# Two gate projections ahead of the last inverse transform in a hybrid encoder block

**Profile.** One profiled execution on the slowest core, in us unless ns is written; L12 is line 12 of the kernel. 1 busy time (PEld: TensorE's weight loads), 2 busy tenths in 40 slices (PEclk: granted clock), 3 DMA queues, 4 the chain that ended last, 5 costly groups with the idle time before them and its releaser, 6 DMA issues.

```text
span 972.2 us, 15704 instructions; the slowest of 8 cores (969.1 to 972.2 us)
## 1 busy us (share of the span) xinstructions
PE 930.0 (96%) x5588; PEld 538.2 (55%) x5628; DVE 670.8 (69%) x819; ACT 430.0 (44%) x649; POOL 68.9 (7%) x107
## 2 busy tenths in 40 slices
PE   4599999999999999999999999998999999999997
PEld 1455787544687644478754468773444444444443
DVE  3888699979689988969997969999111121111477
ACT  5887535338633536753533873352211112111243
POOL 1000000000000000000000000000000002333200
PEclk9799999999999999999999999999999999999999
DMA  8773220763411286221076421129962225031197
GB/s 267 165 155 61 66 66 2 199 148 97 72 46 43 81 201 148 43 66 52 16 181 156 107 50 44 44 65 227 225 199 44 44 46 128 1 52 36 53 293 262
DMA packets 34624, 103.28 MB, mean 106 GB/s; under 512 B 3246, under 2 KB 6062, under 8 KB 32499
## 3 DMA queue, kind: packets, MB, share of 16 engines
q1 hardware_dynamic: 21651, 78.67, 26.5%
q0 software_dynamic: 12896, 23.60, 16.3%
HBM read 109.06 MB, written 15.73 MB: 128 GB/s over the span
## 4 chain that ended last, share of the span: by engine, by line
PE 86%; DVE 5%; issue 4%; ACT 3%; DMA 1%; DVEq 0%; SPq 0%; ACTq 0%
PE ps L506 84%; PE ps L596 1%; DMA s_PW<-zT 1%; DVE s_AR L1341 1%; ACT s_AR L903 1%; PE ps L733 1%; DVE s_HT L1296 0%; PE ps L739 0%; DVE s_AR L1486 0%; ACT s_AR L1027 0%; PE ps L518 0%; PE ps L637 0%; PE ps L532 0%; ACT s_AR L970 0%; DVE s_AR L1477 0%
## 5 line engine op out<-in xcount | busy, mean ns | idle before, releaser
L506 PE MATMUL ps<-s_AR 128*128 128x256 bf16 (+1 forms) x2286 | 347.3, 308 | 4.7 <-DVE s_AR L1486 2.7
L506 PEld LDWEIGHTS ps<-s_AR 128*128 128x128 bf16 x2304 | 225.1, 98 | 115.9 <-issue 7.2
L506 PE MATMUL ps<-s_HT,s_AR 128*128 128x512 bf16 (+1 forms) x1056 | 233.9, 374 | 1.5 <-DVE s_AR L1535 1.1
L506 PE MATMUL ps<-s_HT,s_PW 128*128 128x512 bf16 x768 | 170.3, 379 | 0.0
L506 PEld LDWEIGHTS ps<-s_HT,s_AR 128*128 128x128 bf16 x1056 | 103.6, 98 | 119.9 <-issue 2.2
L506 PEld LDWEIGHTS ps<-s_HT,s_PW 128*128 128x128 bf16 x768 | 75.1, 98 | 85.3
L1341 DVE SCALAR_TENSOR_TENSOR s_AR<-s_AR,s_par 128x1536 f32<-128x1536 f32 x80 | 99.1, 1280 | 4.2 <-ACT s_AR L1004 2.1
L1543 DVE TENSOR_TENSOR s_AR<-ps,s_AR 128x512 bf16<-128x512 f32 x32 | 22.1, 692 | 89.6 <-PE ps L506 89.6
L1550 DVE TENSOR_TENSOR s_AR<-ps,s_AR 128x512 f32<-128x512 f32 x32 | 22.1, 692 | 88.4 <-PE ps L506 88.4
L1193 ACT ACTIVATE s_AR<-ps,s_par 128x512 f32<-128x512 f32 x32 | 22.0, 687 | 88.6 <-DVE s_AR L1550 78.3
L506 PE MATMUL ps<-s_PW,s_AR 128*128 128x512 bf16 x246 | 58.8, 379 | 0.5
(11 more groups left out here) (127 smaller groups left out, 1000.0 us busy)
## 6 DMA issues: line engine op xcount, KB each, us to landing
s_AR<-ftab SPq DMA_DIRECT2D x32, 512.0 KB, 3.8
s_AR<-itab SPq DMA_DIRECT2D x16, 1024.0 KB, 9.3
s_AR<-x_tiles SPq DMA_DIRECT2D x16, 512.0 KB, 13.5
s_PW<-x SPq DMA_DIRECT2D x16, 512.0 KB, 7.0
out<-s_PW SPq DMA_DIRECT2D x15, 512.0 KB, 5.5
s_PW<-w_in POOLq DMA_DIRECT2D x12, 512.0 KB, 9.7
s_AR<-w_in POOLq DMA_DIRECT2D x8, 512.0 KB, 11.1
yhs<-s_AR SPq DMA_DIRECT2D x4, 1024.0 KB, 6.6
```

The costliest lines, as they stand in the source:

```text
L506: last = e.matmul(out, lhsT=l, rhs=r, start=(start and i == 0), stop=(stop and i == len(pairs) - 1))
```

**Timings so far.**

| | us |
|---|---|
| time, median of 3 runs | 974.57 (973.17 to 1100.58) |
| profiled execution, its own time | 973.75 |
| span of its slowest core | 972.2 |
| TensorE busy | 930.0 (96%) |
| VectorE busy | 670.8 (69%) |
| ScalarE busy | 430.0 (44%) |
| GpSimd busy | 68.9 (7%) |

**Reference program.**

```python
h = rms_norm(x, g_norm[l])
proj = h @ w_in[l] + b_in[l]
gates = jax.nn.sigmoid(proj[..., o4:].reshape(B, L, N_BRANCHES, D))
...
v = bidir_long_conv(v * x1, k_fwd, k_bwd, hyena_d[l])
y_h = v * x0 * jax.nn.silu(hy_z)
out_h = y_h @ w_hyena_out[l]
y_p = multiscale_pool_mixer(pl_in, pool_w[l], pool_b[l], pool_scale[l]) * jax.nn.silu(pl_z)
out_p = y_p @ w_pool_out[l]
merged = gates[..., 0, :] * out_h + gates[..., 1, :] * out_p
x = x + merged @ w_out[l]
return rms_norm(x, g_final)
```

**Modification.**

`gate_p(0)` and `gate_p(1)` run between `pool_out(3)` and `inverse(3)`. Since they fill banks 1 and 3, the inverse of quarter 3 takes the banks in the order 0, 2, 4, 5, 6, 7, 1, 3, and its last two groups wait for the sigmoids that empty 1 and 3. Gates 2 to 5 wait for one emptied inverse bank each in place of all. ScalarE may run the first two sigmoids before the inverse is through; their buffers (`tms`) move to where no inverse table lies. The first slab is loaded in two pieces, its first 128 columns with a semaphore of their own. The third and fourth slabs are issued once the parked pool results have landed.

```diff
--- before.py
+++ after.py
@@ -172,7 +172,7 @@
         ld_xt = [sem("ld_xt%d" % k) for k in range(4)]
         st_out = [sem("st_out%d" % k) for k in range(4)]
 
-        st_half = sem("st_half")
+        st_half, ld_wg = sem("st_half"), sem("ld_wg")
         st_d = sem("st_d")
 
         eps_ok, x_sq, x_sd, x_std, x_rstd, x_nd, x_na, x_tr, h_ok, h_oa = (
@@ -281,7 +281,7 @@
             return bank(4 + r if cc == 0 and w == (q > 0) else r)
 
         def ybank(q, s):
-            return bank((s + 4) % 8 if q < 3 else s)
+            return bank((s + 4) % 8 if q < 3 else (0, 2, 4, 5, 6, 7, 1, 3)[s])
 
 
         def filt_t(s, neg, ch):
@@ -388,10 +388,10 @@
             return AR[:, lo:lo + 2048]
 
         def tms(n):
-            return arf(A_FT + (n % 4) * 1024, 512)
+            return arf(A_FT + ((n % 4 + 4) % 6) * 1024, 512)
 
         def tmt(n):
-            return arf(A_FT + 4096 + (n % 2) * 1024, 512)
+            return arf(A_FT + 2048 + (n % 2) * 1024, 512)
 
         gfb = arf(A_K + 16384, 1024)
         junk5 = AR[:, A_K + 18432:A_K + 19456]
@@ -674,8 +674,10 @@
                             e.wait_ge(ly, 16 * (q + 1))
                         if cc == 0:
                             e.wait_ge(ld_it[r], 16 * (q + 1))
-                        if q == 3 and s >= 4:
-                            e.wait_ge(p_sz, 24 + (8, 5, 6, 7)[s - 4])
+                        if q == 3 and 2 <= s < 6:
+                            e.wait_ge(p_sz, 24 + (8, 5, 6, 7)[s - 2])
+                        elif q == 3 and s >= 6:
+                            e.wait_ge(g_sg, s - 5)
                         elif q < 3 and s < 4:
 
                             e.wait_ge(p_sz, 8 * q + (8, 5, 6, 7)[s])
@@ -751,6 +753,24 @@
                     else:
                         e.wait_ge(p_sz, n - 3)
                     group(pbank(k), [(wz[:, dl, j, :], hTr[:, j, r]) for j in range(8)]).then_inc(p_z, 1)
+
+            def gate_p(n):
+                half, dcl, tb = n // 16, n // 4 % 4, n % 4
+                if n == 0:
+                    e.wait_ge(ld_wg, 16)
+                if n in (4, 16):
+                    e.wait_ge(ld_ws[2 * half], 16)
+                if n == 0:
+                    e.wait_ge(l1s, 32)
+                    e.wait_ge(kx_s, 16)
+                if n in (2, 3):
+                    e.wait_ge(i_yh, 24 + 2 * n)
+                if n in (4, 5):
+                    e.wait_ge(i_yh, 27 + n)
+                if n >= 4:
+                    e.wait_ge(g_sg, n - 3)
+                group(bank(2 * (n % 4) + 1), [(ws3(2 * half)[:, dcl, j, :], hTr[:, j, tb])
+                                              for j in range(8)]).then_inc(g_g, 1)
 
             for fs in range(6):
                 filt(fs)
@@ -798,20 +818,11 @@
                 pool_out(q, range(8))
                 if q < 3:
                     u_proj(q + 1, 0, 0)
+                else:
+                    gate_p(0)
+                    gate_p(1)
                 inverse(q)
 
-
-            def gate_p(n):
-                half, dcl, tb = n // 16, n // 4 % 4, n % 4
-                if n % 16 == 0:
-                    e.wait_ge(ld_ws[2 * half], 16)
-                if n == 0:
-                    e.wait_ge(i_yh, 32)
-                    e.wait_ge(p_yp, 32)
-                if n >= 4:
-                    e.wait_ge(g_sg, n - 3)
-                group(bank(2 * (n % 4) + 1), [(ws3(2 * half)[:, dcl, j, :], hTr[:, j, tb])
-                                              for j in range(8)]).then_inc(g_g, 1)
 
             def out_p(n):
                 half, dcl, tb = n // 16, n // 4 % 4, n % 4
@@ -848,7 +859,7 @@
                 group(bank(2 * (n % 4)), [(ws3(5 + 2 * half)[:, dcl, j, :], yh[:, j, tb * 512:(tb + 1) * 512])
                                           for j in range(8)]).then_inc(h_o, 1)
 
-            for n in range(4):
+            for n in range(2, 4):
                 gate_p(n)
             for n in range(32):
                 if n + 4 < 32:
@@ -1177,8 +1188,11 @@
                 pool_gate(q, range(8))
                 if q < 3:
                     u_evac(q + 1, 0, 0)
-            e.wait_ge(i_y, 32)
             for n in range(32):
+                if n == 0:
+                    e.wait_ge(f_s, 48)
+                if n == 2:
+                    e.wait_ge(i_y, 32)
                 e.wait_ge(g_g, n + 1)
                 if n >= 4:
                     e.wait_ge(g_m1, n - 3)
@@ -1587,9 +1601,16 @@
                     e.wait_ge(x_c0, 8)
                 elif i < 4:
                     e.wait_ge(ly, 64)
+                    if i == 2:
+                        e.wait_ge(ld_yp, 32)
                 else:
                     ws_done(e, i - 4)
-                e.dma_start(out=ws(i).rearrange("p (b k) -> p b k", b=4), in_=ws_src[i]).then_inc(ld_ws[i], 16)
+                if i == 0:
+                    e.dma_start(out=ws(0)[:, 0:1024], in_=ws_src[0][:, 0, :]).then_inc(ld_wg, 16)
+                    e.dma_start(out=ws(0)[:, 1024:4096].rearrange("p (b k) -> p b k", b=3),
+                                in_=ws_src[0][:, 1:4, :]).then_inc(ld_ws[0], 16)
+                else:
+                    e.dma_start(out=ws(i).rearrange("p (b k) -> p b k", b=4), in_=ws_src[i]).then_inc(ld_ws[i], 16)
 
             def load_pool_in(q):
                 e.dma_start(out=wl, in_=wpt_v[:, 2 * q:2 + 2 * q, :]).then_inc(ld_wl, 16)
```

**Predicted.** TensorE was taken to bound the kernel where the change acts. Idle 2.7 us and 1.05 us plus 1.4 us of lower clock sum to 5.2 us off the end: 969.5 us predicted, range 967.0 to 973.5.

**Effect.** New time over old: 0.9951, so close to no change.

The kernel after takes 969.87 us (median of 5, 969.11 to 970.27); the kernel before takes 974.57 us. The ratio is 0.9951, 95% interval [0.9937, 0.9965]: 4.7 us less (3.4 to 6.1 by the interval), well clear of the noise and far inside 2%.

What follows compares the result with a forecast made beforehand.

Steps and rivals of the forecast that it cites:

- the clock term: Quarter 3's inverse: granted clock 0.83 around the idle time, 15.45 us against 14.1 us; about 1.4 us lost, expected to go.
- the price of loading without a hold: Parked results before the first pool output group: if they do not land some us sooner, 2 to 4 us go.
- The 2.7 us in front of the inverse: After quarter 3's last pool gate: TensorE's 2.69 us idle for VectorE's gate product, covered by two gate groups of 3.5 us.
- as was said: Quarter 3's inverse: it starts 0.8 us later after the change, already counted in the sum.
- The 1.05 us behind it: Behind quarter 3's inverse: TensorE's 1.05 us idle until VectorE empties the last bank, removed by the new bank order.
- The sum, 5.2 us: Whole kernel: 2.7 + 1.05 + 1.4 = 5.2 us, off the end one for one, since TensorE hardly waits afterwards.
- The first quarter of the slab arrives in time: Gate slab's first quarter: needed at 669.8 us; whole slab issued at about 653 us took some 18.6 us.
- The parked results land sooner: First pool output group, moved to about 692 us: parked results, landing at 694.7 us before, should land some us sooner.
- The strongest way to the other side: Second half's first gate group, about 734 us: held slabs share queues with Hyena results, up to 10 us late; 980 us.

**Why the prediction was right, and where a term was off.**

The prediction was 969.5 us (967.0 to 973.5) for a measured 969.87. Its mechanism was right; off were the reach of the clock term and the price of loading without a hold. **The main cause is TensorE's idle time around the last inverse transform, filled with work that was needed anyway.** With the stretch in front of the inverse filled with unused matmuls, and the idle time behind it removed too, the kernel took 973.17 us (ratio 0.9983 to the kernel before, which takes 975.4 us on that chip); with two needed gate groups there, it took 969.63 us on the same chip (ratio 0.9949). So most of the gain is needed work put where nothing ran; the smaller part is the 1.05 us behind the inverse and the clock. The prediction added three terms: 2.7 us idle in front of the inverse, 1.05 us behind it, and 1.4 us at a lower clock.

- *The 2.7 us in front of the inverse go.* Right. TensorE waited on each core before and on none after. The size is 2.48 us: the 2.69 us were read on a core whose record holds only 62 of the inverse's 64 matmuls, and cores with all 64 show 2.47 or 2.48 us. The two gate groups take longer (3.5 us from their start to the inverse's) than the hole, so the inverse starts later than it did (672.9 us for 672.3 on core 5), as was said.
- *The 1.05 us behind it go.* Right. With each gate waiting for one bank, the loads as in the change and both gates left behind the inverse, this wait was gone and the kernel took 974.89 us beside 975.68 us, ratio 0.9990 [0.9978, 1.0001]; the mean span of its eight cores fell from 972.1 to 971.3 us.
- *1.4 us at the lower clock go.* The mechanism was right, its size and reach were read from one core. Before the change the inverse's 64 matmuls took 15.60 to 15.66 us on cores 2, 5 and 7 and 13.97 us on cores 1, 3 and 4, after the same idle time; cores 0 and 6, each with 62 matmuls recorded, show 15.45 and 13.76 us. So the term was 1.7 us on half of the cores and nothing on the others; on core 0, from which it was read, the two missing matmuls made it 1.4 us and the hole in front 0.2 us too long, which leaves the sum as it was. That idle time was the cause is shown: with the hole filled with unused matmuls the clock stayed at 1.00 on all eight cores. In the granted clock, on core 5 of the kernel before (windows: busy of TensorE, its weight loads, VectorE, ScalarE and GpSimd, then clock, DMA share, GB/s):

```profile
670.00:672.00 2.00, 0.00 (x0) 0.00 (x0) 2.00 (x5) 0.00 (x0) 0.00 (x0) 1.00 0.70 147
672.00:674.00 2.00, 1.71 (x7) 0.82 (x8) 2.00 (x5) 1.26 (x2) 1.42 (x2) 0.83 0.98 354
674.00:676.00 2.00, 2.00 (x7) 0.63 (x5) 2.00 (x4) 0.03 (x1) 0.81 (x2) 0.50 0.52 143
676.00:678.00 2.00, 2.00 (x9) 0.87 (x8) 2.00 (x4) 0.00 (x0) 0.00 (x0) 0.82 1.08 165
```

  and on core 3 of the same execution, after an idle time of the same 2.48 us:

```profile
672.00:674.00 2.00, 2.00 (x11) 0.94 (x10) 2.00 (x5) 1.29 (x2) 1.96 (x3) 1.00 0.84 344
674.00:676.00 2.00, 2.00 (x11) 0.89 (x10) 2.00 (x4) 0.00 (x0) 0.27 (x1) 1.00 0.48 85
```

  On core 5 the clock falls to half, 1.2 of 2.4 GHz, when work has already resumed, and the 2 us from 674 us hold seven matmuls in whole or in part, where core 3 has eleven. The term counts in the time all the same, because the slowest core sets it and in this execution four of the eight lost the clock. The Trainium skill, page "TensorE: Matmul & The Clock Gate", section "What's actually happening", says that the gate judges TensorE by windows that run freely and are not aligned to the program; the trace agrees, with the same 2.47 or 2.48 us costing the clock on cores 2, 5 and 7 and not on 1, 3 and 4.
- *The sum, 5.2 us, comes off the end one for one.* Right within what the runs can tell. The time fell by 4.7 us, with an interval of 3.4 to 6.1 us, so 5.2 is not excluded. The first pool output group came 5.8 us earlier on core 5 (697.63 to 691.87 us: 2.48 idle, 1.05 idle, 1.68 clock, 0.2 because its pool gates ended earlier in this execution, and 0.3 because a group that follows at once starts 0.17 us before the modelled end of the one ahead, twice). In the mean of the cores, of which half had lost the clock, it came 4.9 us earlier, and so did the last matmul. The mean span of the eight cores over several executions fell as much: from 971.9 us (13 executions) to 967.1 us (6) on one chip, 4.8 us. The two profiles compared alone suggest a loss at the end: on core 5 the last matmul came 5.8 us earlier and the span fell by 4.5 us only, 972.1 to 967.6, with 6.7 us from the last matmul to the end before and 7.9 us after. VectorE waited 2.8 us in the last stage for output stores before, and after

```profile
DVE s_PW L1573 <- PE ps L506: 10.9, 10, 2.7
DVE s_PW L1573 <- DMA out<-s_PW: 4.2, 5, 1.8
```

  But the profiled execution of before, with a mean span of 970.9 us, was a short one, so this pair does not show a loss. Why a store is slower in one execution than in another stays open.
- *The first quarter of the slab arrives in time.* Right: it landed 5 us early. The whole slab would not have: loaded in one piece, it made the gates wait 1.0 to 3.4 us, and the kernel took 973.7 us (ratio 0.9982).
- *The parked results land sooner because two slabs are held back; without that 2 to 4 us of the gain would go.* Right in kind, too small in size. On core 5 they landed at 689.4 us, 13.9 us after their issue; without the hold they took 18.7 us. TensorE then waited 1.9 to 4.1 us for them, the clock fell on four cores behind that wait, and the kernel took 975.37 us, as much as before the change: all of the gain, not 2 to 4 us of it. The prediction had not put the clock's price on that wait.
- *The strongest way to the other side, held slabs that come too late for the second half.* It did not happen: TensorE waits for nothing between 655 us and the end on any core of the changed kernel.

**What to carry to other kernels.**

Idle time of the bounding engine is best filled with work that is due anyway and has no tie to what is waited for: here that gained 3.5 us (973.17 to 969.63 us) over the same stretch filled with unused matmuls. Moving work forward makes its data due earlier, and every load on the new path needs its own look: here the weights had to be cut in two, and two later loads held back, and leaving out the first gave back about two thirds of the gain and the second all of it. Before a difference between the ends of two profiles is explained, compare the spans of all executions: the profile of before was 1 us short of its kernel's mean. A wait of TensorE has two prices, its length and on some cores the clock behind it; look at all cores, since the slowest sets the time.

**What the runs showed of the hardware.**

The clock's answer to one idle time of 2.5 us is not the same on every core of one execution: four cores ran part of the inverse at half the clock (about 15.6 us for its matmuls), four did not (about 14.0 us). Nor does the longer wait decide it: with the slab loaded in one piece, cores 1, 3 and 7 needed 4.9 to 6.6 us for two gate groups behind waits of 2.85 to 3.42 us, and core 4 needed 3.6 us behind 2.90 us, as without any; with the two slabs not held back, core 5 lost the clock behind 2.25 us and core 4 kept it behind 3.53 us. The end of the kernel, from the last matmul on, took 6.6 to 10.2 us over all cores and kernels here, with the same instructions in it. And 2 MB of parked results took 18.3 to 20.1 us to land with two slabs of weights issued about 2 us ahead of them, and 13.0 to 14.2 us with those slabs held back.
